# Seven block products for eight in the MLP's down projection, interleaved with the up projection

### What does this kernel compute?

```python
hf = rms_norm(x, norm_mlp[l])                                   # x: 512 x 2048
x = x + jnp.square(jax.nn.relu(hf @ w_up[l])) @ w_down[l]       # w_up 2048 x 8192, w_down 8192 x 2048
return rms_norm(x, norm_final)
```

### What was edited?

The hidden dimension goes in 16 chunks of 512. In each chunk the down projection is done by Strassen's scheme in Winograd's form, on two sets of 1024 output columns: hidden states (512 tokens x 512) and weights (512 x 1024) are cut into quarters, and seven products of 256 x 256 x 512 of sums of quarters take the place of eight. The sums of hidden quarters (S1 to S4, once a chunk) and of weight quarters (T1 to T4, in each set) are made by VectorE in float32 and split after that. Every operand of a product is split in units of 128 x 1024 with a ring of four buffers. The seven products use two pairs of PSUM banks (`aux`) in turn, and accumulate there (P1, then P6, P5 and P3 on top of it in one pair; P2; P7, then P4 on top), and after each product the pair is added into one quarter of `xs`. Four units of the up projection for later chunks stand between the seven products of a set; in the last round the sets 1 to 3 have the seven products alone. Squaring the hidden states moves to ScalarE. The sums of squares of `xs` are taken once, at the end, where the final norm's order of rows changes too.

```diff
-FF_CHUNK = 1024
+FF_CHUNK = 512
+FF_ROUNDS = 7
+PRODUCTS = ("P1", "P2", "P6", "P7", "P5", "P4", "P3")
+WITH_UP = ("P1", "U", "P2", "P6", "U", "P7", "P5", "U", "P4", "P3", "U")
+LAND = {"P1": (0, 0), "P2": (0, 0), "P6": (1, 0), "P7": (1, 1), "P5": (1, 1), "P4": (1, 0), "P3": (0, 1)}
+FRESH = ("P1", "P2", "P7")
+RING = 4
...
+    def bank_pair(s, name):
+        return (aux[0:2], aux[2:4])[(7 * s + PRODUCTS.index(name)) % 2]
...
 # ScalarE, for every unit of weights, and once a chunk for the hidden states
+        def unit_split_hi(n, src, t=0):
+            if n >= RING or not isinstance(t, int) or t:
+                act.wait_ge(unit_used, t * PER_ROUND + (n - RING + 1))
+            nc.scalar.activation(fhi[n % RING][:], src, ACT.Copy).then_inc(unit_hi, 1)
...
+                    nc.scalar.activation(relu_t[m % 2][:], acc[m][:], ACT.Relu).then_inc(up_read, 1)
+                    nc.scalar.activation(hid[:, m - 1, :], relu_t[(m - 1) % 2][:], ACT.Square).then_inc(hid_ready, 1)
...
 # VectorE
+        def unit_split_lo(n, src, t=0):
+            dve.wait_ge(unit_hi, t * PER_ROUND + (n + 1))
+            nc.vector.tensor_tensor(flo[n % RING][:], src, fhi[n % RING][:].bitcast(F32), ALU.subtract).then_inc(unit_lo, 1)
...
+        def land(name, n, s, t):
+            half, side_ = LAND[name]
+            k = 7 * s + PRODUCTS.index(name)
+            dve.wait_ge(unit_used, t * PER_ROUND + (n + 1))
+            dve.wait_ge(pair_free, t * 28 + (k + 2))
+            for i, bank in enumerate(bank_pair(s, name)):
+                m, j = 2 * half + i, 2 * (s % 2) + side_
+                ins = nc.vector.scalar_tensor_tensor(out=xs[:, m, cols(j, BLK)], in0=bank[:], scalar=m_inv[:, m:m + 1],
+                                                     in1=xs[:, m, cols(j, BLK)], op0=ALU.mult, op1=ALU.add)
+            ins.then_inc(pair_free, 1)
...
+        def down_set(t, s, first_round=False, last=False):
+            first, units, c = set_first(s, last), set_units(s, last), 2 * t + s // 2
+            for pos, name in enumerate(units):
+                n = first + pos
+                of, done = four_back(s, pos, last)
+                if done != "U" and not (first_round and of < 0):
+                    land(done, n - 4, of, t)
+                if pos == 1:
+                    mixed_weights("T1", s, t, first, units)
+                if pos == 2:
+                    mixed_weights("T2", s, t, first, units)
+                if pos == 3:
+                    mixed_weights("T3", s, t, first, units)
+                if pos == 4:
+                    mixed_weights("T4", s, t, first, units)
+                if name == "U":
+                    up_lo(n, up // 2, up % 2, t)
+                else:
+                    unit_split_lo(n, t2[:] if name == "P6" else quarter(s, name), t)
...
+        for m, name in enumerate(("P7", "P5", "P4", "P3")):
+            land(name, set_first(3, True) + 3 + m, 3, FF_ROUNDS)
+            final_gain(m, 0)
+        for i, (m, n) in enumerate(((2, 12), (3, 14), (0, 15), (1, 16))):
+            dve.wait_ge(x3_sq, n)
             nc.vector.reduce_sum(f_sum[:, m:m + 1], x_sums[:, m, :], AX).then_inc(f_stat, 1)
+            step(final_gain(m, 1))
...
 # TensorE
+        def down_unit(name, n, s, c, t):
+            pe.wait_ge(unit_lo, t * PER_ROUND + (n + 1))
+            if s % 2 == 0:
+                pe.wait_ge(side_lo, c * 7 + (PRODUCTS.index(name) + 1))
+            pe.wait_ge(pair_free, t * 28 + (7 * s + PRODUCTS.index(name) + 1))
+            a_hi, a_lo = sides[name]
+            for m, bank in enumerate(bank_pair(s, name)):
+                for i in range(2):
+                    nc.tensor.matmul(bank[:], a_hi[:, i, cols(m)], fhi[r][:, i, :], start=i == 0 and name in FRESH, stop=False, ...)
+                    nc.tensor.matmul(bank[:], a_hi[:, i, cols(m)], flo[r][:, i, :], start=False, stop=False, ...)
+                    ins = nc.tensor.matmul(bank[:], a_lo[:, i, cols(m)], fhi[r][:, i, :], start=False, stop=i == 1, ...)
+            ins.then_inc(unit_used, 1)
```

More of the change, by code:

```diff
@@ L62, with set_first, set_units @@
 B_ABR, B_MBR, B_OUT, B_CQ, B_CO, B_FF = 22, 26, 30, 34, 35, 39
-FF_GR = 2 * 4 + 4 * 2
-FF_BLK = 6
+PRODUCTS = ("P1", "P2", "P6", "P7", "P5", "P4", "P3")
[3 more added lines that the diff above has]
+RING = 4
+U_FIRST = 12
+PER_ROUND = 44
+def set_first(s, last=False):
+    return U_FIRST + (11 * s if not last or s < 2 else 11 + 7 * (s - 1))
+def set_units(s, last=False):
+    return PRODUCTS if last and s else WITH_UP
 def uses_before(blk, m):
@@ L290, in score_bank, with side, quarter, four_back @@
         return (acc if h % 2 else aux)[half]
+    def bank_pair(s, name):
+        return (aux[0:2], aux[2:4])[(7 * s + PRODUCTS.index(name)) % 2]
+    def side(name):
+        t, k = {"P1": (0, 0), "P2": (0, 1), "P7": (1, 0), "P4": (1, 1)}[name]
+        return hid[:, 2 * k:2 * k + 2, 2 * t * P:2 * (t + 1) * P]
+    def quarter(s, name):
+        slot, c = {"P1": (2, 0), "P5": (2, 0), "P7": (2, 1), "P2": (3, 0), "P4": (3, 0), "P3": (3, 1)}[name]
+        return wide[slot][:, :, cols(c, BLK)]
+    def four_back(s, pos, last=False):
+        units = set_units(s, last)
+        if pos >= 4:
+            return s, units[pos - 4]
+        return s - 1, set_units(s - 1, last)[pos - 4] if s else WITH_UP[pos - 4]
     x_v = x[0].rearrange("(t p) d -> p t d", p=P)
@@ L407, in _, with load_up, load_down @@
-        for t in range(NT):
+        def load_up(slot, c, part, g):
+            q = 2 * part + g
+            sp.dma_start(raw[slot][:], w_up_v[:, GR * q:GR * q + GR, ds(c * FF_CHUNK, BLK)]).then_inc(raw_loaded[slot], 16)
+        def load_down(slot, c, k, s):
+            sp.dma_start(wide[slot][:], w_down_v[:, ds(c * 4 + 2 * k, 2), cols(s % 2, 2 * BLK)]).then_inc(raw_loaded[slot], 16)
+        for slot in range(2):
+            sp.wait_ge(lo_ready, G_FF - 3 + slot)
+            load_up(slot, 0, 0, slot)
@@ new lines, in _, with down_round @@
+        for slot in range(2):
+            sp.wait_ge(lo_ready, G_FF - 1 + slot)
+            load_up(2 + slot, 0, 1, slot)
+        for slot in range(2):
+            sp.wait_ge(unit_lo, 2 * slot + 2)
+            load_up(slot, 1, 0, slot)
+        def down_round(t, last=False):
+            for s in range(4):
+                at_ = set_first(s - 1, last) if s else set_first(0) - 11
+                n = len(set_units(s - 1, last)) if s else 11
+                with_up = not last or s == 0
+                c, half = 2 * t + s // 2, s + 3
+                sp.wait_ge(unit_lo, t * PER_ROUND + (at_ + (7 if n == 11 else 5)))
+                load_down(2, c, 0, s)
+                if with_up:
+                    sp.wait_ge(unit_lo, t * PER_ROUND + (at_ + n - 2))
+                    load_up(0, 2 * t + half // 2, half % 2, 0)
+                sp.wait_ge(unit_lo, t * PER_ROUND + (at_ + n - (1 if n == 11 else 0)))
+                load_down(3, c, 1, s)
+                if with_up:
+                    sp.wait_ge(unit_lo, t * PER_ROUND + (at_ + n))
+                    load_up(1, 2 * t + half // 2, half % 2, 1)
@@ L408, in _ @@
+        down_round(0)
+        with sp.Fori(1, FF_ROUNDS) as t:
+            down_round(t)
+        down_round(FF_ROUNDS, last=True)
+        sp.wait_ge(unit_used, FF_ROUNDS * PER_ROUND + set_first(1))
+        sp.dma_start(gain_f[:], norm_final.partition_broadcast(P)).then_inc(fin_loaded, 16)
+        for i, t in enumerate((2, 3, 0, 1)):
             for half in range(2):
-                sp.wait_ge(out_ready, 2 * t + half + 1)
+                sp.wait_ge(out_ready, 2 * i + half + 1)
                 sp.dma_start(out_v[:, t, cols(half, D // 2)], xs[:, t, cols(half, D // 2)]).then_inc(out_stored, 16)
@@ L463, in _ @@
         inv_rms(c_rs[:], c_var[:], c_sum[:], D, c_rs_ok)
-        for t in range(NT):
-            pool.wait_ge(f_stat, t + 1)
+        for i, t in enumerate((2, 3, 0, 1)):
+            pool.wait_ge(f_stat, i + 1)
             inv_rms(f_rs[:, t:t + 1], f_var[:, t:t + 1], f_sum[:, t:t + 1], D, f_rs_ok)
@@ L755, in _ @@
             squares(B_CO + j, 3, j, x2_sq, 4 * j + 3)
[L758 to L787, removed]
+        def hidden(c, n, t=0):
+            if not isinstance(c, int) or c:
+                act.wait_ge(side_lo, c * 7)
+            for m in range(5):
+                if m < 4:
+                    if m < 3:
+                        act.wait_ge(up_full, c * 3 + (m + 1))
+                    else:
+                        act.wait_ge(unit_used, t * PER_ROUND + (n + 1))
+                    if m >= 2 or not isinstance(c, int) or c:
+                        act.wait_ge(hid_ready, c * 4 + max(m - 1, 0))
+                    nc.scalar.activation(relu_t[m % 2][:], acc[m][:], ACT.Relu).then_inc(up_read, 1)
+                if m:
+                    act.wait_ge(up_read, c * 4 + m)
+                    nc.scalar.activation(hid[:, m - 1, :], relu_t[(m - 1) % 2][:], ACT.Square).then_inc(hid_ready, 1)
@@ new lines, in side_split_hi @@
```

(216 more changed lines are left out.)

77 lines of the change are left out of this document (53 added, 24 removed).

### Where does the old version spend its time?

One profiled execution on the slowest core, in us unless ns is written; L12 is line 12 of the kernel. 1 busy time (PEld: TensorE's weight loads), 2 busy tenths in 40 slices (PEclk: granted clock), 3 DMA queues, 4 the chain that ended last, 5 costly groups with the idle time before them and its releaser, 6 DMA issues.

```text
span 2941.1 us, 32862 instructions
## 1 busy us (share of the span) xinstructions
PE 2914.4 (99%) x13137; PEld 2393.8 (81%) x13137; DVE 1152.0 (39%) x1503; ACT 911.4 (31%) x1271; POOL 51.2 (2%) x134
## 2 busy tenths in 40 slices
PE   8999999999999999999999999999999999999998
PEld 7888877777788888888878888888888888888887
DVE  6222244444326466522453333333333333333234
ACT  6222233333222223222352322223232322223232
POOL 1000000000000000000000000000000000000000
PEclk9999999999999999999999999999999999999999
DMA  7323223222232243632223322333233222332321
GB/s 259 106 94 100 86 95 105 100 100 100 86 129 86 72 137 105 198 133 100 72 86 100 101 86 100 100 99 95 91 100 100 88 97 100 100 98 87 100 100 71
DMA packets 148407, 306.14 MB, mean 104 GB/s; under 512 B 7561, under 2 KB 7674, under 8 KB 145914
## 3 DMA queue, kind: packets, MB, share of 16 engines
q1 hardware_dynamic: 146906, 294.80, 30.3%
q10 hardware_dynamic: 1440, 10.49, 0.9%
HBM read 290.58 MB, written 14.68 MB: 104 GB/s over the span
## 4 chain that ended last, share of the span: by engine, by line
PE 98%; DVE 1%; ACT 0%; DMA 0%; issue 0%; SPq 0%; POOL 0%; DVEq 0%; POOLq 0%; ACTq 0%
PE acc L1335 31%; PE acc L1337 31%; PE acc L1336 31%; PE aux L1356 1%; PE aux L1431 1%; PE aux L1448 1%; PE aux L1430 1%; PE aux L1440 0%; PE aux L1541 0%; DVE wlo L797 0%; PE aux L1536 0%; PE aux L1531 0%; DMA vec_rows<-in_conv_w 0%; DVE xs L1298 0%; DVE cprob L1200 0%
## 5 line engine op out<-in xcount | busy, mean ns | idle before, releaser
L797 DVE TENSOR_TENSOR wlo<-raw,whi 128x2048 fp32r<-128x2048 f32 x256 | 586.7, 2292 | 1181.0 <-ACT whi L478 1179.8
L1335 PE MATMUL acc<-act_hi,whi 128*128 128x512 f32 x2112 | 834.6, 395 | 0.5 <-DVE act_lo L801 0.5
L1337 PE MATMUL acc<-act_hi,wlo 128*128 128x512 f32 x2112 | 823.4, 390 | 0.0
L1336 PE MATMUL acc<-act_lo,whi 128*128 128x512 f32 x2112 | 822.5, 389 | 0.0
L478 ACT ACTIVATE whi<-raw 128x2048 fp32r<-128x2048 f32 x256 | 489.1, 1911 | 1060.5 <-PE acc L1337 1046.7
L1335 PEld LDWEIGHTS acc<-act_hi,whi 128*128 128x128 f32 x2112 | 396.6, 188 | 88.3 <-issue 6.2
L1337 PEld LDWEIGHTS acc<-act_hi,wlo 128*128 128x128 f32 x2112 | 396.4, 188 | 84.2
L1336 PEld LDWEIGHTS acc<-act_lo,whi 128*128 128x128 f32 x2112 | 396.9, 188 | 78.8
L1336 PE MATMUL acc<-wlo,br_hi 128*128 128x512 f32 x1024 | 398.4, 389 | 0.0
L1337 PE MATMUL acc<-whi,br_lo 128*128 128x512 f32 x1024 | 398.4, 389 | 0.0
L1335 PE MATMUL acc<-whi,br_hi 128*128 128x512 f32 x1024 | 398.4, 389 | 0.0
(11 more groups left out here) (260 smaller groups left out, 2001.5 us busy)
## 6 DMA issues: line engine op xcount, KB each, us to landing
raw<-in_w_in SPq DMA_DIRECT2D x80, 1024.0 KB, 5.0
raw<-in_w_up SPq DMA_DIRECT2D x64, 1024.0 KB, 5.4
raw<-in_w_down SPq DMA_DIRECT2D x64, 1024.0 KB, 5.1
raw<-in_w_out SPq DMA_DIRECT2D x16, 1024.0 KB, 5.1
gates_scratch<-gate_out ACTq DMA_DIRECT2D x10, 1024.0 KB, 3.9
raw<-in_w_ckv SPq DMA_DIRECT2D x8, 1024.0 KB, 11.3
xs<-in_x SPq DMA_DIRECT2D x8, 1024.0 KB, 13.3
raw<-in_w_attn_br SPq DMA_DIRECT2D x8, 1024.0 KB, 8.7
```

Source lines behind the costliest of these rows:

```text
L797: nc.vector.tensor_tensor(wlo[n % 2][:], raw[n % 4][:], whi[n % 2][:].bitcast(F32), ALU.subtract).then_inc(lo_ready, 1)
L1335: nc.tensor.matmul(dst, s_hi, v_hi, start=first, stop=False)
L1336: nc.tensor.matmul(dst, s_hi, v_lo, start=False, stop=False)
L1337: ins = nc.tensor.matmul(dst, s_lo, v_hi, start=False, stop=last)
```

### How fast was the old version?

| what | value |
|---|---|
| time, median of 3 | 2943.64 us (2943.49 to 2944.06) |
| span of the profiled execution | 2941.1 us (32862 instructions) |
| PE (TensorE matmul) | 2914.4 us busy, 99%, 13137 instructions |
| PEld (TensorE weight load) | 2393.8 us busy, 81% |
| DVE (VectorE) | 1152.0 us busy, 39% |
| ACT (ScalarE) | 911.4 us busy, 31% |
| chain of waits that ended last | PE 98%, DVE 1% |
| granted TensorE clock | 9 tenths or more in all 40 slices |
| DMA | 306.14 MB, mean 104 GB/s |

### What was expected?

The prediction took TensorE to bound the kernel where the change acts: 2943.6 us, less 87 for matmuls saved, plus 7 for stalls, 25 for the last three sets and 9 at the end, gives 2898 us, between 2884 and 2930.

### Faster or slower?

New time over old: 0.9836, so faster.

The changed kernel takes 2895.33 us (median of 4, 2894.21 to 2895.78) against 2943.56 us before, 48 us less; the ratio is 0.9836 with a 95% interval of 0.9822 to 0.985. The prediction was 2898 us.

What follows compares the result with a forecast made beforehand.

Steps and rivals of the forecast that it cites:

- The sum: Whole kernel: 2943.6 - 87 + 7 + 25 + 9 = 2898 us.
- the 7 us for stalls: MLP: 7 us allowed in all for stalls around the hidden states.
- the end: Behind the last matmul: an estimated 18 us to the span's end, 9 more than before.
- The saving: Down projection: 3072 matmuls become 2688; 384 x 0.2265 us is 87 us less if TensorE stays the bound.
- VectorE in the ordinary sets: Sets with up units: VectorE needs 32.6 us against TensorE's 40.8, fits at 80%, a ring of four evens it out.
- The rival: Ordinary sets: VectorE can't feed the ring, 44 us for 40.8, 29 sets lose 93 us, near 2984 us; slower 0.06.
- The last three sets: Last round: VectorE needs some 79 us against 57; 22 us and 3 for coupling of additions to bank pairs come back.
- the prediction's items without the store: VectorE after the last product: addition 1.5 us, five gain products at 1.22, four small sums, eight scalings at 0.7.

### Why was the prediction right?

**The measured outcome and its cause.** The kernel is 48 us faster (2943.6 to 2895.3 us) because 384 of the MLP's 6144 large matmuls are gone and TensorE was, and stays, the bound in 29 of the 32 sets of the down projection: the ordinary ones, which have units of the up projection between their products. With 384 matmuls put back into the changed kernel (one of the seven products issued twice in every set), and nothing else, it took 2975.6 us: they are worth 80.3 us. The rest of the change costs 32 us (2975.6 against 2943.8 us for the kernel before in the same rounds). In that kernel's profiled execution 19.1 us of it are in the three sets of the down projection that have no up units between their products (84.3 us for 288 matmuls, which are 65.2 us at 0.2265), and 12.2 us behind the last matmul.

**The sum.** The forecast was 46 us less (87 saved, then 7, 25 and 9 lost), and it was 48. That this is closer than its terms is in part luck: the 7 us for stalls came out at nothing, while the end cost 3 us more than forecast and the MLP began 1.3 us later.

**The saving.** The prediction put it at 384 x 0.2265 = 87 us. The 348 matmuls put back in the 29 ordinary sets moved the start of the last three sets by 78.3 us, 0.225 us each: full price, as forecast. In the last three sets, which have only the seven products, 36 more matmuls cost 1.6 us in place of 8.2.

**VectorE in the ordinary sets.** The prediction said that its work fits at 80% of TensorE's time, and allowed 7 us for stalls. It was 74% (869.5 of 1181 us), and TensorE was busy for all 1181 us and waited nowhere in them. The allowance was the term that came out at nothing. The rival, that VectorE cannot feed the ring and each set takes 44 us, is refuted by the trace: 29 sets of 44 us would be 1276 us. The landing of a product is needed only by the product two later, and between them stands at least one up unit of 24 matmuls, 5.4 us: time in which the landings and splits can catch up.

**The last three sets.** Without up units a set has 84 matmuls, 19.0 us, and the prediction said that VectorE needs 79 us for the three where TensorE needs 57, and that 25 us come back with the coupling. They took 82.7 us, 25.6 us over the 57.1 us of their matmuls. The sum is right, its make-up less so. VectorE's busy time there was 71 us and not 79, although three of the final norm's products with the gain fell into it: one instruction of 1024 columns takes 1.22 us, but the next starts 1.14 us behind it, and the prediction added durations where it should have added distances between starts. And VectorE idled 14.6 us, not 3: 10.1 us for ScalarE's high parts, 3.1 us for sums of squares that the landing does not need, 1.4 us for TensorE. The two errors nearly cancel, which is luck. That VectorE's queue is what these sets hang on was tested from both sides. With half of the matmuls of these sets left out (28.5 us of TensorE's time) the kernel took 2892.9 us, 2.4 less, and VectorE's instructions in them, up to the last split, started within 0.15 us of where they had. With the twelve weight sums left out (13.7 us of VectorE's time) it took 2886.4 us, 9 less. With the sums only moved ahead of the landings, which hides most waits for ScalarE, it took 2890.4 us, 5 less. With the wait for the squares moved behind the landing that does not need it, it took 2891.2 us, 4 less.

**A size of mine that failed.** I expected 18 us from leaving out the twelve weight sums and measured 9. The five idle times of 1.13 us that I had counted with them stayed, since they come from the order in the queue: VectorE signals, ScalarE splits, and VectorE stands still until the high part is there. And of the 13.7 us of work 3.5 came back as longer waits for three things that were no earlier: ScalarE's work on the hidden units, a load of `w_down`, and the squares.

**The end.** The prediction took 18 us from the last matmul for 8.9 before; it took 21.1 us. VectorE's part was right. The last instructions of the kernel after:

```profile
2872.71 1.41 DVE L1462 SCALAR_TENSOR_TENSOR xs<-aux,m_inv,xs 128x512 f32<-128x512 f32 x2 [0.17 <-PE aux L1952]
...
2874.04 1.22 DVE L1556 TENSOR_TENSOR xs<-xs,gain_f 128x1024 f32<-128x1024 f32 x1
...
2880.46 4.23 DVE L1571 TENSOR_SCALAR xs<-xs,f_rs 128x1024 f32<-128x1024 f32 x6
2881.24 7.93 SPq L497 DMA_DIRECT2D out<-xs  x8
...
2885.12 1.42 DVE L1571 TENSOR_SCALAR xs<-xs,f_rs 128x1024 f32<-128x1024 f32 x2 [0.44 <-POOL f_rs L527]
```

VectorE ends at 2886.5 us, 13.9 us behind the last matmul, where the prediction's items without the store come to 13.8. But the span ends 7.3 us after that, where the prediction left 4.2 us for the store, and 3.7 us before the change. These 3.1 us are the part of the end that the prediction missed. The output goes out in eight pieces of 512 KB, and from the first store's issue to the end of the span it is 12.8 us before the change (2928.32 to 2941.1) and 12.6 after (2881.24 to 2893.8): and in this stretch the DMA engines are nearly always busy. Eight us of it before, then after (span, busy us and instructions of PE, PEld, DVE, ACT and POOL, granted clock, DMA share and GB/s):

```profile
2930.30:2938.30 8.00, 1.92 (x9) 1.26 (x7) 6.30 (x12) 1.45 (x4) 2.23 (x5) 0.84 0.94 373
```

```profile
2883.20:2891.20 8.00, 0.00 (x0) 0.00 (x0) 2.83 (x4) 0.00 (x0) 1.72 (x3) 0.50 1.02 405
```

So what made the end 12.2 us longer, by these times, is the moment of the first store: before the change it was issued 3.9 us ahead of the end of the last matmul, since two of the four row tiles were finished while TensorE still worked, and after it 8.6 us behind. VectorE's last instruction is less the measure than its first finished piece. That the last store waits for the DMA engines is read from these rows; no kernel with other stores was run.

**Not explained.** The first matmul of the MLP starts 1.3 us later than before, at 1538.7 us for 1537.4. In the profiled executions of the five edited kernels, which up to there are the same as the changed one, it starts between 1537.9 and 1538.7, so part of the 1.3 us is the spread of executions. No run tells what the rest is.

### What carries over to other kernels?

A scheme that trades matmuls for element-wise work was paid out in full here only where that work hid under matmuls of something else: the sets whose seven products had up units between them ran with TensorE at 100%, three sets of the same seven products alone took 82.7 us for 57.1. So keep some independent matmuls for the last sets, and cost the sets that have none as work of the slower engine plus its in-order waits. In a queue that is the bound, put between a signal to another engine and the instruction that needs its answer a piece of work that does not depend on it, and place each wait at the instruction that needs it: two such moves gave 5 and 4 us here. At the end, count from the first finished piece of the output and not only from the last: eight stores of 512 KB took 12.6 to 12.8 us from the first issue on, whether their pieces came over 9 us or over 5.

### What did the runs show of the hardware?

**The clock.** Behind waits of 2.4 us TensorE's granted clock twice fell to half of full speed, 1.2 GHz, for some matmuls. After the wait that ended at 2865.38 us seven intervals of 0.427 us stand where 0.2265 us is usual (2865.76 to 2868.75, granted 0.52 of full speed), and after the one that ended at 2827.36 us another seven from the fourth matmul on (2828.20 to 2831.18, granted 0.50); each cost TensorE about 1.5 us. Four other waits of 1.8 to 2.4 us, one of them as long (2.40 us, ended at 2821.95 us), had no such drop, and with the wait for the squares moved a drop stood behind a wait of 1.80 us: the length of the wait alone does not tell. The Trainium skill, in "TensorE: Matmul & The Clock Gate", Part 1, gives 426.7 ns and 215.7 ns from start to start for 512 columns at the two levels. The trace agrees at the low level. At the high one this kernel's matmuls of type fp32r start 226.5 ns apart, in the kernel before as in the one after, and the measurement decides; no run here shows why.

**GpSimd beside VectorE.** The power that gives 1/rms is one instruction on a 128 x 1 tile. It takes 0.55 us at the end of the kernel before. After the change two of the four took 1.60 and 2.02 us, while VectorE multiplied 128 x 1024 tiles with the gain:

```profile
2876.58 1.60 POOL L527 TENSOR_TENSOR f_rs<-f_var,half_neg 128x1 f32<-128x1 f32 x1
...
2879.23 2.02 POOL L527 TENSOR_TENSOR f_rs<-f_var,half_neg 128x1 f32<-128x1 f32 x1
```

Its spans are rough, but these are three times as long. The Trainium skill, in "SBUF — State Buffer", section "Who interferes with whom", says that a VectorE instruction with two inputs in SBUF contends with a GpSimd instruction that reads SBUF. The two long spans fit that, since the product with the gain has two inputs in SBUF; the next two of these instructions, beside scalings with one tensor in SBUF, took 1.23 and 0.94 us. Two things do not fit or stay open: VectorE's products took 1.21 to 1.22 us with GpSimd beside them as without, and before the change another GpSimd instruction on a 128 x 1 tile ran beside a product with the gain in 0.56 us:

```profile
2934.54 0.68 DVE L1285 TENSOR_TENSOR xs<-xs,gain_f 128x512 f32<-128x512 f32 x1
2934.71 0.56 POOL L439 TENSOR_SCALAR f_var<-f_sum 128x1 f32<-128x1 f32 x1 [1.60 <-DVE f_sum L1291]
2935.35 0.55 POOL L440 TENSOR_TENSOR f_rs<-f_var,half_neg 128x1 f32<-128x1 f32 x1
```

So the cause of the longer spans is not shown. On the path they cost little, since VectorE waited 0.4 us for GpSimd in all.
